# A hybrid mixer layer on eight cores: two products and the column fixes of the recurrent block move from GpSimd to VectorE

## The chip, the cores and the metric

The program runs on the 8 cores of one Trainium2 chip. Each core has a TensorE (PE in the rows), a VectorE (DVE), a ScalarE (ACT), a GpSimd (POOL) and a SyncE (SP) that issues most transfers. Cores 0 to 5 each make a sixth of 1024 latent tokens, cores 6 and 7 each half of 256 context tokens; all eight run the same instructions on their own data and never wait for each other. The metric is the device time of the slowest core in microseconds, the median of several executions.

## The reference

One layer of a trunk. A modulated norm and an input projection feed three mixers: a long convolution (Hyena), a Fourier mixer and a bidirectional recurrent block. Each mixer is projected to 1024 channels, the three are gated and added, projected, and a gated feed-forward follows. The change is in the recurrent block, which is, for each direction:

```python
r = sigmoid(xb @ w_r + b_r)
i = sigmoid(xb @ w_i + b_i)
log_a = -RG_C * r * softplus(-lam)
a = exp(log_a)
mult = sqrt(-expm1(2.0 * log_a))
if reset: mult[:, L - 1 if reverse else 0] = 1.0
h = scan(a, mult * (i * x))       # h_t = a_t h_(t-1) + b_t
...
y_c = ((h_f + h_b) * gelu(u_ry)) @ w_c
```

## The kernel before

All data is float32. Every engine has its own instruction stream, written by hand; streams meet only through semaphores, and an engine executes its stream strictly in order. Two lists of steps, PH1 and PH2, set the order: each engine walks the same list and emits what is its own in each step. PH1 makes the projections and the filters and stores them; PH2 (from about 440 us on) reads them back and runs the mixers; a feed-forward ends the program.

The recurrent block works on 8 tiles of 128 channels by 1024 tokens ("tile 0" to "tile 7" here), one per i in these steps of PH2:

- `rgG`: TensorE makes four gate products (L1054) in the PSUM ring A; ScalarE takes their sigmoids into `r_b` and `i_b` (L1266), those of `i_b` only when tile i-1 has been scanned (`rg_done`). GpSimd multiplies `i_b` by the input `xr`, for both directions (L855).
- `rgE`: ScalarE makes `a_b` (exp), `t_b` (tanh) and the square of `a_b` in `r_b` (L1276).
- `rgM`: VectorE makes `t_b` = (`r_b` + 1) * `t_b` for both directions (L1601); ScalarE takes the roots of both (L1280), behind a load of its function table.
- `rgT`: GpSimd waits for each root, mends one column of `t_b` (L867, L868) and for the second direction one of `a_b` (L863), and multiplies `i_b` by the root (L869).
- `rgS`: VectorE waits for those products (`b_made`), scans both directions (L1607) and makes this tile's part of `zc` (L1611, L1613); then `rg_done` counts.

Between these steps stand those of the Hyena branch. `vbe` and `vbo` are butterflies on VectorE (L187 to L199, on 128x256 tiles); `Ve` and `Vo` are TensorE's transforms of nine frequency bins (L1021) in the PSUM ring B, each multiplied on VectorE by a filter bin `k_in` (L1537, L1538) and put together on GpSimd (L847, L848) before VectorE may reuse its temporaries; `inv` and `ibf` go back to tokens, and `ibf` ends in `z_made`, for which the transfers of `fn_u` and so the steps `fc` wait; `tr` are transposes. `ry` and `g` are projections that TensorE makes in ring A between them. `ya`, `yb`, `yc` are the output products of the three branches in ring B, evicted by VectorE (L1623, L1626); `yc` needs all eight tiles.

Ring A and ring B are four PSUM banks each: TensorE may fill a fifth only when the first has been taken. `i_b` ends as the input of the scan. In PH2 the steps of three tiles stand like this:

```python
    s += [("rgG", 1), ("inv", 0), ("rgE", 1)] + fill(1) + [("rgM", 1), ("rgT", 1), ("ibf", 0)] + fill(8) + [("rgS", 1)]
...
    s += [("Ve", 0, 1), ("tr", 1, 0), ("rgT", 2), ("Vo", 0, 1)] + fill(2) + [("rgS", 2)]
...
    s += [("rgG", 7), ("rgE", 7), ("fc", 3), ("rgM", 7), ("rgT", 7), ("ya", 0), ("rgS", 7), ("fy", 0), ("yb", 0)]
```

Tiles 1, 4 and 5 have `rgT` right behind `rgM`, followed by butterflies (1, 4) or bin products (5); tile 7 has it right behind `rgM` and ahead of `ya`.

Of the kernel before, what the change touches and what calls it, by code (L numbers as in the profile page):

```python
# [11 lines left out]
ALU = mybir.AluOpType  # L12
# [5 lines left out]
LAT, CTX = 1024, 256  # L18
# [35 lines left out]
V_KEEP, V_RESET, V_MASK = V_ST + 2 * KD, V_ST + 2 * KD + 1, V_ST + 2 * KD + 2  # L54
# [431 lines left out]
def build_program(nc, dr):  # L486

    ctx = ExitStack()
    with ctx:
        def sem(name):  # L490
            return ctx.enter_context(nc.semaphore(name))
# [7 lines left out]
        vec = sb(ctx, "vec", [P, V_ALL])  # L499
# [84 lines left out]
        r_b, i_b, a_b, t_b = ([sb(mixers, f"{x}_b{d}", [P, L]) for d in range(2)] for x in "riat")  # L584
        xr = [sb(mixers, f"xr{s}", [P, L]) for s in range(2)]
# [19 lines left out]
        A = Ring(sem, "a", ps[0:4], a_order)  # L605
# [9 lines left out]
        xr_in, mats_in = [sem(f"xr_in{s}") for s in range(2)], sem("mats_in")  # L615
# [23 lines left out]
        k_used = sem("k_used")  # L639
        za_made = sem("za_made")  # L640
        a_made, m2_made, mroot_made = sem("a_made"), sem("m2_made"), sem("mroot_made")
        b_made, rg_done = sem("b_made"), sem("rg_done")
        merged_made, x1_made, sq2_made, root2_made, rstd2_made, h2_made = (
            sem("merged_made"), sem("x1_made"), sem("sq2_made"), sem("root2_made"), sem("rstd2_made"), sem("h2_made"))
        silu_made, act_made, down_done = sem("silu_made"), sem("act_made"), sem("down_done")
# [4 lines left out]
        tt, ts, stt = nc.vector.tensor_tensor, nc.vector.tensor_scalar, nc.vector.scalar_tensor_tensor  # L650
# [155 lines left out]
        @block.gpsimd  # L806
        def _(pool):
            own = Chain(pool, pool_step)
            ptt, pts = nc.gpsimd.tensor_tensor, nc.gpsimd.tensor_scalar

            for kind, i, *_ in PH1:
                if kind == "K":

                    part, parity = PARTS[i // 2 % 2], i % 2
                    if i == 8:

                        pool.wait_ge(kinv_made, 2)
                        pool.dma_start(kbias[:], dr["kbias"][1:2]).then_inc(kbias_in[1], 16)
                    for n, bins in enumerate(K_BANKS[parity]):
                        at = K_AT["K", i, n]  # L820
                        k = kst[at % KST][:, 0:len(bins), :]
                        SMALL.taken(pool, ("K", i, n))
                        dst = dr["k_s"][i // 4, bins[0]:bins[-1] + 1:2, :, part, :] if len(bins) > 1 else \
                            dr["k_s"][i // 4, bins[0]:bins[0] + 1, :, part, :]
                        pool.dma_start(dst.rearrange("f p c -> p f c"), k).then_inc(kst_stored[at % KST], 16)
                if kind in ("blk", "fn"):

                    w = WIDE_AT[kind, i]
                    WIDE.taken(pool, (kind, i))
                    dst = dr["fn_s"][i // 2, i % 2] if kind == "fn" else dr["u_s"][i]  # L830
                    pool.dma_start(dst, u_out[w % U_OUT][:]).then_inc(u_stored[w % U_OUT], 16)  # L831
            for s in range(KST):
                pool.wait_ge(kst_stored[s], 16 * len([u for u in K_UNITS if K_AT[u] % KST == s]))
            for s in range(U_OUT):
                pool.wait_ge(u_stored[s], 16 * len([u for u in wide_order if WIDE_AT[u] % U_OUT == s]))
            SMALL.all_taken(pool)
            pool.sem_inc(first_over, 1)

            for item in PH2:
                kind, i = item[0], item[1]  # L840
                if kind in V_BINS:

                    for f in V_BINS[kind]:
                        at = V_AT[i, item[2], f]
                        t1, t2 = product_parts(at)
                        pool.wait_ge(parts_made, at + 1)
                        own.loose(ptt(spec[:, 2 * f, :], t1[:, 0, :], t2[:, 1, :], ALU.subtract))  # L847
                        own(ptt(spec[:, 2 * f + 1, :], t1[:, 1, :], t2[:, 0, :], ALU.add))  # L848
                        pool.sem_inc(spec_made, 1)
                if kind == "rgG":  # L850
                    pool.wait_ge(xr_in[i % 2], 16 * (i // 2 + 1))
                    for d in range(2):
                        for t in range(2):
                            A.taken(pool, ("gate", i, 2 * d + 1, t))
                        own.loose(ptt(i_b[d][:], i_b[d][:], xr[i % 2][:], ALU.mult))  # L855
                if kind == "rgT":
                    own.settle()
                    for d in range(2):
                        pool.wait_ge(mroot_made, 2 * i + d + 1)
                        if d == 1:  # L860

                            last = a_b[d][:, CTX - 1:CTX]
                            own(ptt(last, last, vec[:, V_KEEP:V_KEEP + 1], ALU.mult))  # L863

                        first = 0 if d == 0 else CTX - 1
                        col = t_b[d][:, first:first + 1]
                        own(ptt(col, col, vec[:, V_KEEP:V_KEEP + 1], ALU.mult))  # L867
                        own(ptt(col, col, vec[:, V_RESET:V_RESET + 1], ALU.add))  # L868
                        ptt(i_b[d][:], i_b[d][:], t_b[d][:], ALU.mult).then_inc(b_made, 1)  # L869

        @block.tensor
        def _(pe):
# [437 lines left out]
        def _(dve):  # L1310
            own = Chain(dve, dve_step)
# [73 lines left out]
            for kind, i, *rest in PH1:  # L1385
# [48 lines left out]
                if kind == "bf":  # L1434
                    if i >= 2:

                        last = i - 2
# [18 lines left out]
                if kind == "ada":  # L1456

                    t = TILE[kind, i]
# [45 lines left out]
                if kind == "blk":  # L1504
# [4 lines left out]
                    if i < 8:  # L1509
                        col = V_HY + 4 * i  # L1510
                        own(stt(out[:, 1:L], src[:, 0:L - 1], vec[:, col:col + 1], out[:, 1:L], ALU.mult, ALU.add))
                        last = 2
                    else:
# [3 lines left out]
                        last = 3  # L1517
# [25 lines left out]
            for item in PH2:  # L1543
# [47 lines left out]
                if kind == "own":  # L1591
                    for c in range(2 * i, 2 * i + 2):
# [3 lines left out]
                        dve.sem_inc(B.free_sem(("own", c)), 1)  # L1596
                        dve.sem_inc(za_made, 1)
                if kind == "rgM":
                    for d in range(2):
                        dve.wait_ge(a_made, 2 * i + d + 1)  # L1600
                        stt(t_b[d][:], r_b[d][:], 1.0, t_b[d][:], ALU.add, ALU.mult).then_inc(m2_made, 1)  # L1601
                if kind == "rgS":
                    for d in range(2):
                        dve.wait_ge(b_made, 2 * i + d + 1)
                        step = slice(None) if d == 0 else slice(None, None, -1)
                        col = V_ST + d * KD + i
                        own(nc.vector.tensor_tensor_scan(t_b[d][:, step], a_b[d][:, step], i_b[d][:, step],  # L1607
                                                         vec[:, col:col + 1], ALU.mult, ALU.add))
                    own.add(ts(state[:, i, 0:1], t_b[0][:, CTX - 1:CTX], 1.0, None, ALU.mult))
                    own.add(ts(state[:, i, 1:2], t_b[1][:, 0:1], 1.0, None, ALU.mult))  # L1610
                    own(tt(zc[:, i, :], t_b[0][:, mine], t_b[1][:, mine], ALU.add))  # L1611
                    A.taken(dve, ("ry", i))
                    own(tt(zc[:, i, :], zc[:, i, :], ry_o[:, i, :], ALU.mult))  # L1613
                    dve.sem_inc(rg_done, 1)
# [206 lines left out]
```

## Time and profile before

| | us |
|---|---|
| three executions | 1024.46, 1026.26, 1052.26 |
| median | 1026.26 |
| the profiled execution, its own time | 1021.47 |
| its span on the slowest core, core 3 | 1019.7 |
| spans of cores 0 to 3 | 1008.4 to 1019.7 |
| spans of cores 4 to 7 | 994.0 to 1005.1 |

The mean granted TensorE clock was 0.862 to 0.888 of full speed on cores 0 to 3 and 0.907 to 0.933 on cores 4 to 7. A row of a timeline gives the start, the duration, the engine, the line of the kernel, the operation, what it writes and reads, and in brackets how long the engine had been idle and what it had waited for. A count such as x2 joins equal neighbours in one row.

### The profile page before, as it was taken

How to read it: one execution, taken by the hardware profiler on the slowest of the kernel's cores; microseconds unless marked ns; L12 is line 12 of the kernel's file. 1: busy time of each engine (PE TensorE's matmuls, PEld its weight loads, DVE VectorE, ACT ScalarE, POOL GpSimd, SP SyncE). 2: the span in 40 equal slices, each digit the busy share in tenths (PEclk: the TensorE clock that was granted, in tenths of full speed). 3: DMA queues.
4: the chain of work that ended last, by engine and by line, in shares of the span. 5: the costliest groups of instructions: out<-in, count | busy, mean ns of one | idle time of the engine just before them, and what ended most of it. 6: DMA issues, size and time to landing. Idle time of an engine off the chain costs nothing.

```text
span 1019.7 us, 11595 instructions; the slowest of 8 cores (994.0 to 1019.7 us)
## 1 busy us (share of the span) xinstructions
PE 911.1 (89%) x4380; PEld 769.9 (76%) x4380; DVE 625.6 (61%) x1052; ACT 298.7 (29%) x378; POOL 194.4 (19%) x209
## 2 busy tenths in 40 slices
PE   2238889999999979998999899999998998999994
PEld 0026567789897768886878778797766998999993
DVE  4888887798779988525659978679743522000002
ACT  5235121330331321214454615243475011000001
POOL 0000010010120010102442363841664000000000
PEclk9569788787889978887889878888898999999998
DMA  8691243345345343358615532238322675777772
GB/s 261 193 322 55 83 141 112 109 164 171 129 137 179 109 178 136 116 176 293 205 53 165 186 124 89 84 106 273 97 80 66 192 217 164 219 223 226 230 229 40
DMA packets 50365, 161.43 MB, mean 158 GB/s; under 512 B 6051, under 2 KB 10740, under 8 KB 49414
## 3 DMA queue, kind: packets, MB, share of 16 engines
q1 hardware_dynamic: 44454, 140.77, 44.5%
q0 software_dynamic: 5856, 19.93, 5.1%
q8 instruction: 35, 0.57, 0.3%
q14 instruction: 20, 0.16, 0.0%
HBM read 140.04 MB, written 20.63 MB: 158 GB/s over the span
## 4 chain that ended last, share of the span: by engine, by line
PE 60%; DVE 23%; DMA 6%; issue 4%; ACT 3%; POOL 2%; SPq 1%; DVEq 0%; ACTq 0%; POOLq 0%
PE ps L984 17%; PE ps L879 6%; PE ps L881 6%; PE ps L880 6%; PE ps L944 5%; PE ps L1108 5%; DMA raw<-in_weights 4%; PE ps L1021 4%; PE ps L1054 2%; DVE t_b L1607 2%; DVE ab L196 1%; DVE raw L1464 1%; PE ps L1044 1%; DVE spec L187 1%; DVE spec L190 1%
## 5 line engine op out<-in xcount | busy, mean ns | idle before, releaser
L879 PE MATMUL ps<-h_hi,w_hi 128*128 128x512 f32 x256 | 111.0, 434 | 23.5 <-DVE h_lo L1476 23.5
L984 PE MATMUL ps<-h,raw 128*128 128x171 f32 x704 | 108.0, 311 | 2.8 <-DVE h L1640 2.8
L881 PE MATMUL ps<-h_hi,w_lo 128*128 128x512 f32 x256 | 108.1, 422 | 0.0
L880 PE MATMUL ps<-h_lo,w_hi 128*128 128x512 f32 x256 | 108.0, 422 | 0.0
L984 PEld LDWEIGHTS ps<-h,raw 128*128 128x128 f32 x704 | 105.1, 192 | 3.4 <-issue 3.0
L984 PEld LDWEIGHTS ps<-h_own,raw 128*128 128x128 f32 x576 | 98.1, 216 | 4.5 <-issue 3.0
L984 PE MATMUL ps<-h_own,raw 128*128 128x171 f32 (+1 forms) x576 | 99.2, 341 | 2.5 <-ACT i_b L1266 1.6
L1655 DVE TENSOR_TENSOR acts<-acts,ps 128x171 f32<-128x171 f32 x22 | 7.3, 332 | 138.9 <-PE ps L984 138.9
L879 PEld LDWEIGHTS ps<-h_hi,w_hi 128*128 128x128 f32 x256 | 53.4, 209 | 40.1 <-issue 22.9
L831 POOL DMA_DIRECT2D scratch_u_s<-u_out x16 | 9.0, 561 | 332.5 <-DVE u_out L1518 332.5
L944 PE MATMUL ps<-ab,fwd 128*128 128x256 f32 x256 | 68.7, 431 | 0.0
L1021 PE MATMUL ps<-ab,fwd 128*128 128x256 f32 x256 | 68.3, 436 | 0.0
L1021 PEld LDWEIGHTS ps<-ab,fwd 128*128 128x128 f32 x256 | 56.7, 223 | 10.5 <-issue 0.3
L1054 PE MATMUL ps<-xr,r_mats 128*128 128x512 f32 x128 | 64.0, 659 | 0.0
L944 PEld LDWEIGHTS ps<-ab,fwd 128*128 128x128 f32 x256 | 56.0, 220 | 9.8
L881 PEld LDWEIGHTS ps<-h_hi,w_lo 128*128 128x128 f32 x256 | 53.3, 208 | 11.7
L880 PEld LDWEIGHTS ps<-h_lo,w_hi 128*128 128x128 f32 x256 | 53.4, 209 | 11.2
L1238 ACT ACTIVATE u_out<-ps,vec 128x1024 f32<-128x1024 f32 x16 | 19.3, 1203 | 145.5 <-PE ps L881 145.5
L1464 DVE SCALAR_TENSOR_TENSOR raw<-raw,c_row 128x1024 f32<-128x1024 f32 x48 | 57.1, 1220 | 7.1 <-DMA raw<-in_weights 6.5
L855 POOL TENSOR_TENSOR i_b<-i_b,xr 128x1024 f32<-128x1024 f32 x16 | 42.3, 2665 | 93.6 <-ACT i_b L1266 93.6
L1108 PE MATMUL ps<-acts,raw 128*128 128x171 f32 x352 | 54.3, 308 | 0.0
L1108 PEld LDWEIGHTS ps<-acts,raw 128*128 128x128 f32 x352 | 51.9, 190 | 0.0
(218 smaller groups left out, 1658.8 us busy)
## 6 DMA issues: line engine op xcount, KB each, us to landing
raw<-in_weights SPq DMA_DIRECT2D x194, 512.0 KB, 4.7
k_in<-scratch_k_s SPq DMA_DIRECT2D x36, 256.0 KB, 4.6
scratch_u_s<-u_out POOLq DMA_DIRECT2D x16, 512.0 KB, 3.9
scratch_k_s<-kst POOLq DMA_DIRECT2D x32, 256.0 KB, 6.6
x_in<-in_x SPq DMA_DIRECT2D x8, 512.0 KB, 10.6
u_in<-scratch_u_s SPq DMA_DIRECT2D x8, 512.0 KB, 5.9
xr<-scratch_u_s SPq DMA_DIRECT2D x8, 512.0 KB, 3.7
decay<-in_decay SPq DMA_DIRECT2D x2, 1024.0 KB, 12.2
```

The lines of the kernel that those rows point to most:

```text
L855: own.loose(ptt(i_b[d][:], i_b[d][:], xr[i % 2][:], ALU.mult))
L879: mm(out, w_pair[0], x_pair[0], start=first, stop=False)
L880: mm(out, w_pair[0], x_pair[1], start=False, stop=False)
L881: return mm(out, w_pair[1], x_pair[0], start=False, stop=last)
L944: ins = mm(out, fwd[:, f, w, :], ab1[:, DFT_ROWS[f"{name}{f}"], :], start=m == 0, stop=m == len(terms) - 1)
L984: ins = mm(ring.place(u)[:, 0:width], w_at(k), x_at(k), start=k == 0, stop=k == count - 1)
L1021: ins = mm(B.place(u)[:, part * HC:(part + 1) * HC], fwd[:, f, w, :], ab[:, DFT_ROWS[f"{name}{f}"], :], start=m == 0, stop=m == len(terms) ...
L1054: mm(A.place(u), r_mats[:, w, :], xr[i % 2][:, BANK * t:BANK * (t + 1)], start=True, stop=True).then_inc(A.done_sem(u), 1)
L1108: ins = mm(ps[4 + m // 2][:, m % 2 * 256:m % 2 * 256 + OWN], raw[t % RAW][:, m * P:(m + 1) * P], acts[j % 3][:], start=j == 0 and m % 2 == ...
L1238: fn(u_out[w % U_OUT][:], WIDE.place((kind, i)), ACT.Identity, bias=vec[:, bias:bias + 1], scale=vec[:, mid:mid + 1]).then_inc(tap1_made, 1)
L1464: stt(tile, tile, 1.0, c_row[:], ALU.mult, ALU.mult, accum_out=mod[:, i:i + 1]).then_inc(ada_used, 1)
L1607: own(nc.vector.tensor_tensor_scan(t_b[d][:, step], a_b[d][:, step], i_b[d][:, step], vec[:, col:col + 1], ALU.mult, ALU.add))
```

## The change

The steps `rgG` and `rgT` disappear from GpSimd's stream. VectorE makes the two products with `xr` at the start of `rgM`, ahead of the two `t_b` of that step, and gets a step `rgT` that waits for each root, mends the columns (one fused instruction instead of two for `t_b`) and makes the product with the root. The semaphore `b_made` goes: the scan is now behind its inputs on the same engine. The lists PH1 and PH2 are the same.

```diff
@@ -639,7 +639,7 @@
         k_used = sem("k_used")
         za_made = sem("za_made")
         a_made, m2_made, mroot_made = sem("a_made"), sem("m2_made"), sem("mroot_made")
-        b_made, rg_done = sem("b_made"), sem("rg_done")
+        rg_done = sem("rg_done")
         merged_made, x1_made, sq2_made, root2_made, rstd2_made, h2_made = (
             sem("merged_made"), sem("x1_made"), sem("sq2_made"), sem("root2_made"), sem("rstd2_made"), sem("h2_made"))
         silu_made, act_made, down_done = sem("silu_made"), sem("act_made"), sem("down_done")
@@ -847,26 +847,6 @@
                         own.loose(ptt(spec[:, 2 * f, :], t1[:, 0, :], t2[:, 1, :], ALU.subtract))
                         own(ptt(spec[:, 2 * f + 1, :], t1[:, 1, :], t2[:, 0, :], ALU.add))
                         pool.sem_inc(spec_made, 1)
-                if kind == "rgG":
-                    pool.wait_ge(xr_in[i % 2], 16 * (i // 2 + 1))
-                    for d in range(2):
-                        for t in range(2):
-                            A.taken(pool, ("gate", i, 2 * d + 1, t))
-                        own.loose(ptt(i_b[d][:], i_b[d][:], xr[i % 2][:], ALU.mult))
-                if kind == "rgT":
-                    own.settle()
-                    for d in range(2):
-                        pool.wait_ge(mroot_made, 2 * i + d + 1)
-                        if d == 1:
-
-                            last = a_b[d][:, CTX - 1:CTX]
-                            own(ptt(last, last, vec[:, V_KEEP:V_KEEP + 1], ALU.mult))
-
-                        first = 0 if d == 0 else CTX - 1
-                        col = t_b[d][:, first:first + 1]
-                        own(ptt(col, col, vec[:, V_KEEP:V_KEEP + 1], ALU.mult))
-                        own(ptt(col, col, vec[:, V_RESET:V_RESET + 1], ALU.add))
-                        ptt(i_b[d][:], i_b[d][:], t_b[d][:], ALU.mult).then_inc(b_made, 1)
 
         @block.tensor
         def _(pe):
@@ -1596,12 +1576,31 @@
                         dve.sem_inc(B.free_sem(("own", c)), 1)
                         dve.sem_inc(za_made, 1)
                 if kind == "rgM":
+                    dve.wait_ge(xr_in[i % 2], 16 * (i // 2 + 1))
+                    for d in range(2):
+                        for t in range(2):
+                            A.taken(dve, ("gate", i, 2 * d + 1, t))
+                        own.add(tt(i_b[d][:], i_b[d][:], xr[i % 2][:], ALU.mult))
                     for d in range(2):
                         dve.wait_ge(a_made, 2 * i + d + 1)
                         stt(t_b[d][:], r_b[d][:], 1.0, t_b[d][:], ALU.add, ALU.mult).then_inc(m2_made, 1)
+                if kind == "rgT":
+                    own.settle()
+                    for d in range(2):
+                        dve.wait_ge(mroot_made, 2 * i + d + 1)
+                        keep = vec[:, V_KEEP:V_KEEP + 1]
+                        if d == 1:
+
+                            last = a_b[d][:, CTX - 1:CTX]
+                            own.add(tt(last, last, keep, ALU.mult))
+
+                        first = 0 if d == 0 else CTX - 1
+                        col = t_b[d][:, first:first + 1]
+                        own(stt(col, col, keep, vec[:, V_RESET:V_RESET + 1], ALU.mult, ALU.add))
+                        own.add(tt(i_b[d][:], i_b[d][:], t_b[d][:], ALU.mult))
+                    own.settle()
                 if kind == "rgS":
                     for d in range(2):
-                        dve.wait_ge(b_made, 2 * i + d + 1)
                         step = slice(None) if d == 0 else slice(None, None, -1)
                         col = V_ST + d * KD + i
                         own(nc.vector.tensor_tensor_scan(t_b[d][:, step], a_b[d][:, step], i_b[d][:, step],
```

VectorE's stream at tile 1, whose steps are `inv`, `rgM`, `rgT`, `ibf`; L1582 is the eviction of `inv`, L187 the first butterfly. Before:

```order
L1582 TENSOR_TENSOR ab<-ps,kinv 128x256
L1582 TENSOR_TENSOR ab<-ps,kinv 128x512 x4
L1601 SCALAR_TENSOR_TENSOR t_b<-r_b,t_b 128x1024 x2
L187 TENSOR_TENSOR spec<-ab 128x768
L190 TENSOR_TENSOR spec<-ab 128x768
```

and now, where L1583 is the product with `xr`, L1599 and L1595 the columns and L1600 the product with the root:

```order
L1583 TENSOR_TENSOR i_b<-i_b,xr 128x1024 x2
L1586 SCALAR_TENSOR_TENSOR t_b<-r_b,t_b 128x1024 x2
L1599 SCALAR_TENSOR_TENSOR t_b<-t_b,vec 128x1
L1600 TENSOR_TENSOR i_b<-i_b,t_b 128x1024
L1595 TENSOR_TENSOR a_b<-a_b,vec 128x1
L1599 SCALAR_TENSOR_TENSOR t_b<-t_b,vec 128x1
L1600 TENSOR_TENSOR i_b<-i_b,t_b 128x1024
L187 TENSOR_TENSOR spec<-ab 128x768
```

Seven instructions have come between the eviction and the butterflies, and the first L1599 waits for ScalarE's root. At tile 7 VectorE's stream was

```order
L1613 TENSOR_TENSOR zc<-zc,ry_o 128x171
L1601 SCALAR_TENSOR_TENSOR t_b<-r_b,t_b 128x1024 x2
L1623 TENSOR_TENSOR merged<-ps,g_o 128x171 x8
L1607 SCALAR_TENSOR_TENSOR t_b<-a_b,vec,i_b 128x1024 x2
L1609 TENSOR_SCALAR state<-t_b 128x1
```

(L1607 is the pair of scans) and is now

```order
L1586 SCALAR_TENSOR_TENSOR t_b<-r_b,t_b 128x1024 x2
L1599 SCALAR_TENSOR_TENSOR t_b<-t_b,vec 128x1
L1600 TENSOR_TENSOR i_b<-i_b,t_b 128x1024
L1595 TENSOR_TENSOR a_b<-a_b,vec 128x1
L1599 SCALAR_TENSOR_TENSOR t_b<-t_b,vec 128x1
L1600 TENSOR_TENSOR i_b<-i_b,t_b 128x1024
L1622 TENSOR_TENSOR merged<-ps,g_o 128x171 x8
L1606 SCALAR_TENSOR_TENSOR t_b<-a_b,vec,i_b 128x1024 x2
```

so the eight evictions of `ya`, L1623 before and L1622 now, have moved behind the wait for the roots.

## Rows read from the trace of the kernel before

**Rows 1.** the page: its head, and the chain that ended last, by engine
```profile
span 1019.7 us, 11595 instructions; the slowest of 8 cores (994.0 to 1019.7 us)
...
PE 60%; DVE 23%; DMA 6%; issue 4%; ACT 3%; POOL 2%; SPq 1%; DVEq 0%; ACTq 0%; POOLq 0%
```

**Rows 2.** busy us by stretch: TensorE, weight loads, VectorE, ScalarE, GpSimd; granted clock
```profile
490.00:765.00 275.00, 269.07 (x1145) 215.90 (x1144) 210.25 (x328) 126.07 (x157) 136.30 (x133) 0.85 0.39 129
```

**Rows 3.** groups by line, VectorE, 440 to 800 us (busy, mean | idle)
```profile
L1607 DVE TENSOR_TENSOR_SCAN t_b<-a_b,vec,i_b 128x1024 f32<-128x1024 f32 x16 | 40.0, 2498 | 15.3 <-POOL i_b L869 13.7 <-DVE temps L1538 1.0
...
L1537 DVE TENSOR_TENSOR temps<-ps,k_in 128x512 f32<-128x512 f32 x36 | 24.9, 691 | 24.3 <-POOLq L849 15.5 <-DVE temps L1538 3.4 <-DMA k_in<-scratch_k_s 3.2
```

**Rows 4.** groups by line, GpSimd, 440 to 800 us
```profile
L855 POOL TENSOR_TENSOR i_b<-i_b,xr 128x1024 f32<-128x1024 f32 x16 | 42.3, 2665 | 93.6 <-ACT i_b L1266 93.6
...
L869 POOL TENSOR_TENSOR i_b<-i_b,t_b 128x1024 f32<-128x1024 f32 x16 | 38.4, 2398 | 1.3
...
L847 POOL TENSOR_TENSOR spec<-temps 128x256 f32<-128x256 f32 x36 | 29.7, 825 | 47.0 <-DVEq L1541 45.3 <-POOL spec L848 1.8
```

**Rows 5.** one line, L1382, a VectorE product (ns min, median, max)
```profile
L1382 DVE TENSOR_TENSOR w_lo<-raw,w_hi x20: 1212/1221/1226, 62.5 to 417.0; 128x1024 fp32r<-128x1024 f32 x20
```

**Rows 6.** timeline, VectorE, tile 1 (start us, us, ..., [idle before])
```profile
532.15 2.35 DVE L1601 SCALAR_TENSOR_TENSOR t_b<-r_b,t_b 128x1024 f32<-128x1024 f32 x2
...
538.57 2.57 DVE L187 TENSOR_TENSOR spec<-spec 128x256 f32<-128x256 f32 x1
...
541.06 0.41 DVE L190 TENSOR_TENSOR spec<-spec 128x256 f32<-128x256 f32 x1
...
542.07 2.57 DVE L187 TENSOR_TENSOR spec<-spec 128x256 f32<-128x256 f32 x1
```

**Rows 7.** timeline, GpSimd, tile 1
```profile
538.44 2.42 POOL L869 TENSOR_TENSOR i_b<-i_b,t_b 128x1024 f32<-128x1024 f32 x1
```

**Rows 8.** timeline, ScalarE, the roots of tiles 1, 5, 6, 7
```profile
535.98 2.00 ACT L1280 ACTIVATE t_b<-t_b 128x1024 f32<-128x1024 f32 x2
...
720.31 2.00 ACT L1280 ACTIVATE t_b<-t_b 128x1024 f32<-128x1024 f32 x2
...
757.53 2.00 ACT L1280 ACTIVATE t_b<-t_b 128x1024 f32<-128x1024 f32 x2
...
781.96 2.00 ACT L1280 ACTIVATE t_b<-t_b 128x1024 f32<-128x1024 f32 x2
```

**Rows 9.** timeline, TensorE, three starts after idle time
```profile
562.76 12.54 PE L984 MATMUL ps<-h_own,raw 128*128 128x171 f32 x80 [1.56 <-ACT i_b L1266]
...
710.48 5.90 PE L984 MATMUL ps<-fn_t,fn_u 128*128 128x342 f32 x16 [0.31 <-DMA fn_u<-scratch_fn_s]
...
780.79 7.98 PE L984 MATMUL ps<-x_o,raw 128*128 128x171 f32 x40 [4.96 <-ACT h_own L1283]
```

**Rows 10.** timeline, VectorE, tiles 2, 5 and 6
```profile
595.05 0.69 DVE L1537 TENSOR_TENSOR temps<-ps,k_in 128x512 f32<-128x512 f32 x1 [3.23 <-DMA k_in<-scratch_k_s]
...
717.93 2.36 DVE L1601 SCALAR_TENSOR_TENSOR t_b<-r_b,t_b 128x1024 f32<-128x1024 f32 x2
...
729.09 0.69 DVE L1537 TENSOR_TENSOR temps<-ps,k_in 128x512 f32<-128x512 f32 x1 [4.15 <-POOLq L849]
...
766.81 2.35 DVE L1607 TENSOR_TENSOR_SCAN t_b<-a_b,vec,i_b 128x1024 f32<-128x1024 f32 x1 [2.79 <-POOL i_b L869]
```

**Rows 11.** timeline, VectorE, first and fifth eviction of `ya`
```profile
781.48 0.33 DVE L1623 TENSOR_TENSOR merged<-ps,g_o 128x171 f32<-128x171 f32 x1
...
785.38 0.34 DVE L1623 TENSOR_TENSOR merged<-ps,g_o 128x171 f32<-128x171 f32 x1 [1.53 <-PE ps L984]
```

**Rows 12.** busy time by stretch, and TensorE's granted clock, around 783 us
```profile
780.80:783.40 2.60, 2.60 (x9) 2.60 (x10) 1.68 (x4) 2.59 (x3) 0.19 (x1) 0.50 0.00 0
...
785.30:789.00 3.70, 3.70 (x27) 3.70 (x27) 1.13 (x4) 0.00 (x0) 3.46 (x5) 1.00 0.67 237
```

**Rows 13.** timeline, GpSimd, tile 1 on core 5
```profile
511.61 12.23 POOL L867 TENSOR_TENSOR t_b<-t_b,vec 128x1 f32<-128x1 f32 x1 [9.85 <-ACT t_b L1280]
```

## The prediction

> **What bounds the kernel now.** I read the page first. The chain that ended last lies 60% on TensorE, 23% on VectorE and only 2% on GpSimd [rows 1], so what GpSimd does counts only through those who wait for it. Then the stretch in which the recurrent block runs, 490 to 765 us: there TensorE is busy 269 of 275 us at a granted clock of 0.85, VectorE 210 and GpSimd 136 [rows 2]. TensorE's busy time is modelled, so the reader should look for the places where it starts after an idle time. Three matter: 1.56 us behind ScalarE's sigmoid of `i_b`, which stands behind the scan of tile 1; 0.31 us behind the transfer of `fn_u`, which stands behind `ibf` of the second half; and 4.96 us behind an eviction by ScalarE, which stands behind the scan of tile 6 [rows 9]. So TensorE carries this stretch, and VectorE reaches the end at a few joints.
>
> VectorE pays for GpSimd in two ways. It waits openly: the scans 13.7 us for L869, the bin products 15.5 us for GpSimd's sums L849 [rows 3]. And it is held: a 128x256 butterfly takes 0.41 us at 541.06 but 2.57 us at 538.57 and 542.07, just as GpSimd's 2.42 us product of 538.44 runs [rows 6, 7]. Ten instructions of VectorE are held like this from tile 1 to tile 5, two in each, by 2.16 us each. The Trainium skill (SBUF — State Buffer, "Who interferes with whom") calls this an exclusive lock for VectorE instructions with two SBUF inputs; the rows agree, 2.57 us against 0.41.
>
> **What the change removes from VectorE.** The open scan waits, 13.7 us. Of the waits for GpSimd's sums, two long ones, in tiles 3 and 5: one is 4.15 us [rows 10], the other 4.36 by the same pattern; both came from GpSimd doing its root products between two bins, and fall back to the usual 0.44, so 7.6 us. The holds, 10 x 2.16 = 21.6 us. Together 42.9 us.
>
> **What it adds to VectorE.** 32 products of 128x1024. VectorE's like product takes 1.22 us [rows 5], and a pair ends 2.35 us after its start [rows 6], so one costs 1.13 to 1.22: 36 to 39 us. 24 column instructions; none of their fused form stands in the trace, so I bound one between nothing and the 0.41 us of a 128x256 butterfly, and take 0.25 with its wait, nearer the upper end because most of such a short instruction is fixed cost: 6 us, 0 to 10. Sum 42 to 45 us (36 to 49 at the ends), against 42.9 removed. On GpSimd 42.3 + 38.4 us go [rows 4], which ended nothing by themselves. So **VectorE's load does not change**; what changes is where in its stream the time lies, and that is worked out joint by joint on core 3.
>
> Tile 1: the pair of `t_b` starts at 532.15, and the butterflies of `ibf` follow at 534.4. Now the two `xr` products go ahead (2.3 us), so the pair ends at 536.7. ScalarE's first root cannot start before 535.98 in either kernel, since its queue and table load are ahead of it, and the two take 2.00 [rows 8]: ready 537.1 and 538.1. VectorE then mends a column and multiplies (to 538.6) and does it again (to 540.2). So `ibf` starts 5.8 us later, but its two held butterflies give back 4.3: **+1.5 us** at the scan of tile 1, and by the 1.56 us idle [rows 9] TensorE has no cover there.
>
> Tiles 2 and 3: the butterflies of tile 2 give back 4.3 against 2.3 for the `xr` products, so the +1.5 is worked off before TensorE next needs VectorE, at the transposes; I carry 0. `rgT` of tile 2 (2.9 us: two products and the columns) now stands on VectorE ahead of `Vo`, whose first bin waited 3.23 us for `k_in` [rows 10]: hidden by that transfer, and 2.9 if it landed early. In tile 3 it takes the place of the 4.36 us wait.
>
> Tile 4 is like tile 1: +2.3 for the `xr` products, +2.9 for `rgT` and no cover, -4.3: **+0.9 us** at `z_made`, hence at `fn_u`, for which TensorE waits already [rows 9].
>
> Tile 5: the butterflies give back 4.3, the `xr` products take 2.3, so the pair of 717.93 [rows 10] ends at 718.2; but ScalarE's roots still start at 720.31 [rows 8] and are ready at 721.4 and 722.3. `rgT` ends at 724.0, and the nine bins start 3.8 us later than their 720.2, but lose the 4.15 us wait in the middle down to 0.44. With the 0.9 above, **+1.0 us** at the scan of tile 5. (TensorE's `fc` in between is held up by 2 us for want of a bank, and stands again in front of the same joint.)
>
> Tile 6 is the clear gain. The roots start at 757.53 [rows 8], the first is ready at 758.6, and the second scan ran from 766.81 to 769.16 [rows 10]: 10.6 us. On VectorE it is column and product 1.5, columns and product 1.6, two scans 4.7, with small gaps 8.1: **-2.5 us**. The `xr` products of tiles 6 and 7 lie in VectorE's wait for ScalarE (cost 0; 2.3 if that wait were gone). TensorE's start at 780.79 is then 1.5 us earlier.
>
> Tile 7 takes it back. VectorE evicted `ya` from 781.48 on, while GpSimd waited for the roots [rows 11]. Now `rgT` stands ahead. The roots would start at 781.96 - 1.5 = 780.5 and be ready at 781.5 and 782.6; `rgT` ends near 784.7, and the first bank of ring B comes free at 785.2 instead of 781.9. TensorE makes the fourth product of `ya` as soon as `fc` is evicted, from 779.3 on, and stops until 785.2. After its idle 4.96 us it ran in the profile at a granted clock of 0.50, the 1.2 GHz level, and from 785.30 at 1.00 [rows 12]: its first two products took the 4.5 us from 780.79 to 785.3 (the second of them is evicted at 785.38 [rows 11]), the last three of the 7.98 us [rows 9] 1.16 each, so the slow start cost 2.2. Four products are left; with a second slow start they end at 785.2 + 4.7 + 2.2 = 792.1 instead of 788.8. **+3.3 us**, bounded by +1.1 without the slow start and +5 if tile 6 gave nothing. `fy`, `yb`, `yc` and the rest follow from there without another wait for VectorE, since the scan of tile 7 would end near 798 and `yc` starts past 801.
>
> **The sum.** +3.3 us on the profiled execution's 1021.47, so 1024.8. The median of the three shown is 1026.26, 4.8 above that execution; I put the same step on it: **1029.5 us**, no change that a measurement tells, which for this kernel takes about 2% (20 us).
>
> **Rivals.** *The freed VectorE comes through:* on core 5 one 128x1 column fix took 12.23 us on GpSimd, starved by back-to-back butterflies [rows 13], and its scans then waited longer. If no root wait shows, VectorE's own work on its path is 8 x (2.3 + 2.9) = 41.6, less the `xr` products of tiles 6 and 7 (4.6) and `rgT` of tile 2 (2.9), 34.1 against 42.9 removed: -8.8, or 1017.5. It needs VectorE to be what ends last from tile 0 to tile 7. For it: VectorE's wait at 729.09. Against it: the roots' own start times [rows 8], which VectorE does not set.
>
> *The holds stay:* GpSimd keeps 72 sums of 0.73 to 0.9 us [rows 4], with two SBUF inputs like the new products, and these now stand between bins in tiles 0, 3 and 5. Each product there, 6 in all with the scans behind them, may be held once, about 0.8 us, and in tile 2 2.9 us show if `k_in` lands early: +3.3 + 4.8 + 2.9 = +11: 1037. The Trainium skill (Perfetto Trace Analysis, "Optimizing Scalar/DVE Operations") warns of this, that shifting work between these two engines might not help since they share a read port. By that rule alone the step would be 0 plus the waits, 1026 to 1037; the 2.57 us of rows 6 show the port, not yet this pairing.
>
> *Root waits in every tile:* VectorE is strictly in order. Behind its new wait for the root stand the evictions that free ring B; TensorE stops at the fifth bank, for the 3.3 us above, and restarts at the 1.2 GHz level for another 2.2. If this happened in all eight tiles, 8 x 5.5 = 44, less 13.7 of scan waits, +30: 1056. It decides when more than about six tiles stop TensorE. Against it: in tiles 0, 2 and 3 five or nine bins lie between `rgM` and `rgT`, each with two products of 0.69 us [rows 3], longer than both roots.
>
> *It does not do what it says* has no room: the streams show the instructions moved.
>
> **How the numbers follow.** Forecast (1024 to 1034) 0.60; freed VectorE (1010 to 1024) 0.20; holds stay (1034 to 1045) 0.14; root waits everywhere 0.05; something faster than all of these 0.01. The range leaves out the lower third of the second case and the top of the third with all beyond, 0.07 and 0.09: 1014 to 1043. Faster by over 2% (below 1005.7) 0.02, within 2% 0.92, slower (above 1046.8) 0.06.
>
> **What would show it.** No VectorE butterfly of 2.5 us left; L1600 at 1.2 us; a wait of VectorE for ScalarE's root (L1280) ahead of L1599 in tiles 1, 5, 6 and 7, none in 0, 2, 3; scans without a wait; tile 6 from first root to last scan in about 8.1 us; the first eviction of `ya` some 4 us behind `rgM`, and TensorE idle between the fourth and fifth product of `ya` at a clock of 0.5 afterwards. I am wrong if TensorE stops in tiles where it did not, or if `ya` is not held.

## Result: 4.1% slower on the first chip, under 1% on others

| first measurement | us |
|---|---|
| before, four executions | 1024.46, 1026.26, 1051.5, 1052.26 |
| after, four executions | 1065.81, 1066.18, 1066.58, 1068.27 |
| after, median | 1066.38 |
| ratio, with 95% interval | 1.041 (1.036 to 1.046) |

The ratio leaves out the two executions of the kernel before that ended at 1051 and 1052; with them it would be 1.026. Forecast were 1029.5 and a range up to 1043.

The page of the profiled execution after (1066.58 us), head and chain, for [rows 1]. The span grew by 45 us. The chain could be followed back over 39% of it only, so its shares can't be set beside those of before; in that last part TensorE has 30 of the 39.

```profile
span 1064.6 us, 11573 instructions; the slowest of 8 cores (1034.2 to 1064.6 us)
...
PE 30%; DVE 6%; ACT 1%; DMA 1%; issue 1%; SPq 0%; DVEq 0%; ACTq 0%
```

Where the time lies is seen by cutting the slowest core of each kernel at two marks, the last instruction of tile 0's scan step (`zc` times `ry_o`) and the last eviction of `yc`:

| | before, core 3 | after, core 4 | difference |
|---|---|---|---|
| start to end of tile 0 | 521.1 | 519.1 | -2.0 |
| tiles 1 to 7 and `yc` | 300.0 | 317.5 | +17.5 |
| output projection and feed-forward | 198.6 | 228.0 | +29.4 |

The largest part lies behind the change, in 22 equal groups of 48 products that no step of the change touches. Busy time by stretch in the middle of them, first core 3 of the kernel before, then cores 3 and 4 of the kernel after (columns as in [rows 2], counts in brackets, the granted clock third from the end):

```profile
880.00:960.00 80.00, 80.00 (x552) 80.00 (x551) 3.99 (x12) 3.76 (x12) 0.00 (x0) 1.00 0.77 226
```
```profile
core 3: us, PE busy (x) PEld busy (x) DVE busy (x) ACT busy (x) POOL busy (x), PEclk, DMA share, GB/s
880.00:960.00 80.00, 80.00 (x552) 80.00 (x551) 4.00 (x12) 3.54 (x12) 0.00 (x0) 1.00 0.74 226
core 4: us, PE busy (x) PEld busy (x) DVE busy (x) ACT busy (x) POOL busy (x), PEclk, DMA share, GB/s
880.00:960.00 80.00, 80.00 (x458) 80.00 (x457) 2.99 (x9) 3.06 (x10) 0.00 (x0) 0.81 0.55 189
```

TensorE is 100% busy in all three, at 1.00 or at 0.81; in 80 us it makes 552 products or 458. The 22 x 48 = 1056 products of the feed-forward take 1056 x 80/552 = 153.0 us at the one and 184.5 us at the other: 31.4 us, close to the 29.4. In this execution cores 2 and 3 stand at 1.00 and the other six at 0.81; in the profiled execution of the kernel before all eight stood at 1.00 in this stretch. Behind the last `yc` cores 2 and 3 took 200.7 and 200.1 us, the six others 222.4 to 228.2, the eight cores of the kernel before 195.9 to 201.0: what this part lost goes with the level. Why the level fell was not to be read from these two traces, and the experiments turn on it.

In the block itself the trace on core 3 answers most of the prediction's signs. The stretch of [rows 2], here to a little past tile 6 and so 15 us longer: GpSimd falls from 136 to 57 us, VectorE rises from 210 to 228, and the clock is 0.82 instead of 0.85. From the end of tile 0 to the end of tile 6, the same work in both, VectorE is busy 193.7 us before and 203.8 after.

```profile
490.00:780.00 290.00, 281.96 (x1150) 223.10 (x1149) 227.93 (x381) 131.96 (x163) 56.75 (x72) 0.82 0.36 116
```

VectorE's groups by line, 490 to 800 us, for [rows 3]: the scans (L1606) wait for nothing but VectorE itself, and the bins (L1517) wait 7.0 us for GpSimd's sums instead of 15.5, but now 9.2 for TensorE, which was not among the three largest waits before.

```profile
L1606 DVE TENSOR_TENSOR_SCAN t_b<-a_b,vec,i_b 128x1024 f32<-128x1024 f32 x16 | 40.0, 2500 | 1.8 <-DVE temps L1518 1.0
L1517 DVE TENSOR_TENSOR temps<-ps,k_in 128x512 f32<-128x512 f32 x36 | 24.9, 692 | 19.3 <-PE ps L1001 9.2 <-POOLq L849 7.0 <-DVE temps L1518 3.0
...
L1600 DVE TENSOR_TENSOR i_b<-i_b,t_b 128x1024 f32<-128x1024 f32 x16 | 20.6, 1286 | 0.5
...
L1599 DVE SCALAR_TENSOR_TENSOR t_b<-t_b,vec 128x1 f32<-128x1 f32 x16 | 4.3, 269 | 5.0 <-ACT t_b L1260 3.8 <-DVE temps L1518 0.8 <-DVE vt L1539 0.3
```

VectorE's timeline in tile 0 and tile 1, for [rows 6]. In tile 1 the wait for the root is 0.37 us, and the butterfly that was held for 2.57 takes 0.42. In tile 0 GpSimd's last sum still runs, and the first product takes 1.72 instead of 1.23:

```profile
506.81 1.72 DVE L1600 TENSOR_TENSOR i_b<-i_b,t_b 128x1024 f32<-128x1024 f32 x1
...
528.38 2.35 DVE L1583 TENSOR_TENSOR i_b<-i_b,xr 128x1024 f32<-128x1024 f32 x2
530.65 2.35 DVE L1586 SCALAR_TENSOR_TENSOR t_b<-r_b,t_b 128x1024 f32<-128x1024 f32 x2
533.38 0.22 DVE L1599 SCALAR_TENSOR_TENSOR t_b<-t_b,vec 128x1 f32<-128x1 f32 x1 [0.37 <-ACT t_b L1260]
...
540.50 0.42 DVE L187 TENSOR_TENSOR spec<-spec 128x256 f32<-128x256 f32 x1
```

Behind the scan of tile 3 TensorE stops where it did not stop on this core before. It is at `inv` while VectorE is in the two scans, and waits 3.04 us until VectorE evicts; on cores 4 to 7 the kernel before has the same stop, 2.2 to 3.4 us long.

```profile
649.61 5.53 DVE L1606 TENSOR_TENSOR_SCAN t_b<-a_b,vec,i_b 128x1024 f32<-128x1024 f32 x2 [0.33 <-DVE temps L1518]
```
```profile
656.63 1.22 PE L1012 MATMUL ps<-spec,inv 128*128 128x256 f32 x2 [3.04 <-DVE ab L1562]
```

Tile 5, VectorE and then TensorE, for [rows 10]: VectorE waits 1.52 us for the root, so the bins start late; TensorE finds no free bank for 2.73 us, makes `fc` later, and VectorE waits 4.35 us for TensorE, two bins behind the place where the 4.15 us wait for GpSimd had been.

```profile
717.65 0.22 DVE L1599 SCALAR_TENSOR_TENSOR t_b<-t_b,vec 128x1 f32<-128x1 f32 x1 [1.52 <-ACT t_b L1260]
...
733.16 0.69 DVE L1517 TENSOR_TENSOR temps<-ps,k_in 128x512 f32<-128x512 f32 x1 [4.35 <-PE ps L1001]
```
```profile
722.02 1.34 PE L1001 MATMUL ps<-ab,fwd 128*128 128x256 f32 x4 [2.73 <-DVEq L1519]
723.84 7.18 PE L964 MATMUL ps<-fn_t,fn_u 128*128 128x342 f32 x16 [0.48 <-DVEq L1519]
```

Tile 7, VectorE, TensorE and the clock by stretch, for [rows 9, 11, 12]: the first eviction of `ya` (L1622) stands behind the root's products, TensorE stops for 3.61 us between the fourth and the fifth product of `ya`, and runs on at 0.50, the 1.2 GHz level, and then at 0.81.

```profile
785.80 0.22 DVE L1599 SCALAR_TENSOR_TENSOR t_b<-t_b,vec 128x1 f32<-128x1 f32 x1 [1.57 <-ACT t_b L1260]
...
787.51 1.22 DVE L1600 TENSOR_TENSOR i_b<-i_b,t_b 128x1024 f32<-128x1024 f32 x1
788.77 0.34 DVE L1622 TENSOR_TENSOR merged<-ps,g_o 128x171 f32<-128x171 f32 x1
```
```profile
779.91 5.79 PE L964 MATMUL ps<-x_o,raw 128*128 128x171 f32 x32
789.31 7.00 PE L964 MATMUL ps<-x_o,raw 128*128 128x171 f32 x32 [3.61 <-DVEq L1623]
```
```profile
789.30:791.50 2.20, 2.19 (x8) 2.20 (x9) 1.01 (x3) 0.00 (x0) 0.00 (x0) 0.50 0.00 0
...
792.50:796.00 3.50, 3.50 (x22) 3.50 (x21) 0.67 (x2) 0.00 (x0) 0.00 (x0) 0.81 0.42 119
```

### The profile page after: what moved, and what is told of

The parts are those of the page before. It is cut to its first block and busy times, and to the rows that moved or that the text cites. A ratio compares the mean times of both kernels' runs of the same rounds, so it can differ in the third digit from the quotient of the medians.

```text
span 1064.6 us, 11573 instructions; the slowest of 8 cores (1034.2 to 1064.6 us)
## 1 busy us (share of the span) xinstructions
PE 955.6 (90%) x4380; PEld 810.9 (76%) x4380; DVE 647.2 (61%) x1108; ACT 299.1 (28%) x378; POOL 95.9 (9%) x137
## 5 line engine op out<-in xcount | busy, mean ns | idle before, releaser
L964 PE MATMUL ps<-h,raw 128*128 128x171 f32 x704 | 126.5, 348 | 2.8 <-DVE h L1639 2.8
L964 PEld LDWEIGHTS ps<-h,raw 128*128 128x128 f32 x704 | 123.4, 221 | 3.4 <-issue 3.0
L964 PEld LDWEIGHTS ps<-h_own,raw 128*128 128x128 f32 x576 | 102.0, 223 | 2.8 <-DMA raw<-in_weights 1.2
L964 PE MATMUL ps<-h_own,raw 128*128 128x171 f32 (+1 forms) x576 | 102.8, 350 | 0.9 <-DMA raw<-in_weights 0.9
L1034 PE MATMUL ps<-xr,r_mats 128*128 128x512 f32 x128 | 67.1, 686 | 0.0
L1088 PE MATMUL ps<-acts,raw 128*128 128x171 f32 x352 | 63.6, 343 | 0.0
L861 PEld LDWEIGHTS ps<-h_hi,w_lo 128*128 128x128 f32 x256 | 53.9, 211 | 11.7
L1088 PEld LDWEIGHTS ps<-acts,raw 128*128 128x128 f32 x352 | 61.1, 218 | 0.0
L1286 ACT ACTIVATE acts<-ps 128x171 f32<-128x171 f32 x22 | 6.9, 313 | 168.6 <-PE ps L964 168.6
L1034 PEld LDWEIGHTS ps<-xr,r_mats 128*128 128x128 f32 x128 | 27.8, 218 | 33.5 <-issue 33.0
```

The costliest lines, as they stand in the source:

```text
L861: return mm(out, w_pair[1], x_pair[0], start=False, stop=last)
L964: ins = mm(ring.place(u)[:, 0:width], w_at(k), x_at(k), start=k == 0, stop=k == count - 1)
L1034: mm(A.place(u), r_mats[:, w, :], xr[i % 2][:, BANK * t:BANK * (t + 1)], start=True, stop=True).then_inc(A.done_sem(u), 1)
L1088: ins = mm(ps[4 + m // 2][:, m % 2 * 256:m % 2 * 256 + OWN], raw[t % RAW][:, m * P:(m + 1) * P], acts[j % 3][:], start=j == 0 and m % 2 == ...
```

## Experiments

**Both kernels again, and each half of the change, on a second chip.** The theories: the clock of TensorE made the loss (A), or VectorE's new waits (B). Two kernels without an edit, and two halves: in one the `rgT` step stays on GpSimd, in the other the products with `xr`.

```diff
 input product only, VectorE's rgM:
+    tt(i_b[d][:], i_b[d][:], xr[i % 2][:], ALU.mult).then_inc(bx_made, 1)
 GpSimd's rgT, unchanged but for:
+    pool.wait_ge(bx_made, 2 * i + d + 1)
```
```diff
 root product only, GpSimd's rgG stays:
+    ptt(i_b[d][:], i_b[d][:], xr[i % 2][:], ALU.mult).then_inc(bx_made, 1)
 VectorE's rgT as in the change, and ahead of it:
+    dve.wait_ge(bx_made, 2 * i + d + 1)
```

> The kernel before, once more, for the spans and granted clocks of its single cores. Theory A (clock): the 41 us are mostly TensorE's granted clock, which fell to 0.81 in the feed-forward on six cores of the changed kernel and stayed at 1.00 there in the kernel before; the same fall should then be seen on some cores of the kernel before too, as executions of 1051 us with cores of 0.82 to 0.85, and cores at a mean clock of 0.90 or more should end at 994 to 1008. Theory B (waits): the changed kernel loses its time by VectorE's new waits; no core of the kernel before should pass 1030 at any clock.

> The changed kernel, once more, for its single cores. Theory A (clock): cores at a mean clock of 0.90 or more end at 993 to 1010, as those of the kernel before do, within 5 us; cores near 0.82 to 0.85 end at 1060 to 1068; nearly every execution has one core of the second kind, so the slowest core stays at 1066. Theory B (waits): at equal mean clock a core of the changed kernel is 20 us or more behind one of the kernel before.

> Only the products with xr on VectorE; the root's products and column fixes stay on GpSimd. Theory A (clock): which half does it is not fixed by waits; a core's span follows its mean clock as in the two kernels, and the slowest is either near 1025 or near 1060, not a sum of the halves. Theory B (waits): the root waits are gone from VectorE, so this half costs at most 5 us: 1021 to 1030.

> Only the root's products and the column fixes on VectorE; the products with xr stay on GpSimd. Theory A (clock): as for the other half, 1025 or 1060 by the clock of the slowest core. Theory B (waits): this half holds the new waits for the root and nearly the whole loss, 1055 to 1066.

| second chip | median us | ratio to before (95%) |
|---|---|---|
| before again | 1039.6 | 1.002 (1.000 to 1.004) |
| after again | 1046.1 | 1.008 (1.005 to 1.010) |
| input product only | 1041.0 | 1.003 (1.001 to 1.005) |
| root product only | 1048.2 | 1.008 (1.004 to 1.012) |

Here the change costs 0.8%. The kernel before ran at 1037.05 (32 runs). In the feed-forward both kernels have the same clock, 0.85 on the slowest core (core 5 of before, then core 4 of after):

```profile
880.00:960.00 80.00, 80.00 (x478) 80.00 (x478) 3.32 (x10) 3.13 (x10) 0.00 (x0) 0.85 0.63 196
```
```profile
880.00:960.00 80.00, 80.00 (x478) 80.00 (x478) 3.33 (x10) 3.12 (x10) 0.00 (x0) 0.85 0.62 196
```

So neither theory held in its numbers: in the profiled executions no core fell to 0.81 for the whole feed-forward as A has it, and cores of 0.89 in the mean ended at 1020 to 1028; and B's 20 us at equal clock shrink to 8. What stays of B is that the root's products carry nearly all of it. Single executions ended later, with the lowest core of one die at 0.79 to 0.82 in the mean, where no other execution went below 0.83: three of 44 of the unchanged kernel (1056.7, 1060.9, 1067.6), two of 14 with the input product only (1054), one of 9 with the root product only (1074.6), and none of the 12 with the whole change. The joints, at nearly equal clock (0.85 to 0.86 in the mean of this stretch), as the mean over the eight cores of the time between the ends of tiles (the last `zc` of each), us:

| end of tile to end of tile | before | after | input only | root only |
|---|---|---|---|---|
| 0 to 1 | 41.0 | 42.0 | 43.4 | 43.0 |
| 1 to 2 | 46.8 | 45.5 | 44.8 | 46.8 |
| 2 to 3 | 49.3 | 48.8 | 49.5 | 48.8 |
| 3 to 4 | 40.6 | 41.4 | 42.0 | 39.7 |
| 4 to 5 | 44.6 | 46.7 | 42.7 | 49.0 |
| 5 to 6 | 24.1 | 21.4 | 24.1 | 21.5 |
| 6 to 7 | 24.9 | 31.8 | 24.6 | 31.5 |
| 7 to last `yc` | 29.0 | 28.9 | 29.0 | 29.0 |
| sum | 300.3 | 306.5 | 300.1 | 309.3 |

The 1.003 of the input product alone is not in these joints (300.1 against 300.3). Most of it is no effect of the edit: the unchanged kernel, run once more, came out at 1.002 itself, and 1.4 us are left between the two medians. By the same offset the change costs 6 us against "before again" and 8 against the 32 runs. Tile 7 is seen on TensorE, core 5 of before and then of after: the 64 products of `ya` run through, or stop for 4.18 us in the middle.

```profile
768.42 11.40 PE L984 MATMUL ps<-x_o,raw 128*128 128x171 f32 x64
```
```profile
762.54 6.02 PE L964 MATMUL ps<-x_o,raw 128*128 128x171 f32 x32
772.74 7.48 PE L964 MATMUL ps<-x_o,raw 128*128 128x171 f32 x32 [4.18 <-DVEq L1623]
```

**The order of the steps, and zeros in the feed-forward, on a third chip.** Two versions of the changed kernel in another order, and both kernels with the feed-forward's input multiplied by zero (its outputs are then not the layer's). The diffs of the lists show only the part that moves. The "2.3 GFLOP" in one expectation is wrong: 171 tokens x 1024 x 2816 x 3 products x 2 are 3.0; nothing hangs on it.

```diff
 ya first:
-("rgM", 7), ("rgT", 7), ("ya", 0), ("rgS", 7)
+("rgM", 7), ("ya", 0), ("rgT", 7), ("rgS", 7)
 roots late, besides:
-("rgM", 1), ("rgT", 1), ("ibf", 0)] + fill(8) + [("rgS", 1)]
+("rgM", 1), ("ibf", 0)] + fill(8) + [("rgT", 1), ("rgS", 1)]
 (and rgT 4 and 5 likewise from behind rgM to ahead of rgS)
```
```diff
 zeros, in both kernels:
-ts(h2[:, k, :], h2[:, k, :], mod[:, 3 * KD + k:3 * KD + k + 1], None, ALU.add).then_inc(h2_made, 1)
+ts(h2[:, k, :], h2[:, k, :], 0.0, None, ALU.mult).then_inc(h2_made, 1)
```

> The changed kernel with the evictions of ya ahead of the root's products in tile 7, nothing else. On the chip of the last four runs the changed kernel lost 8 us (1046 against 1037), and from the end of tile 6 to the last eviction of yc the mean of its cores took 6.7 us longer, with TensorE waiting 4.2 us for the first eviction of ya. If that joint is the loss where both kernels run at one clock, this gives back 6 to 7 us: 1039 to 1041 beside 1037, and no wait of TensorE for ya of over 1 us. If the loss is spread over VectorE's other root waits: 1044 to 1046.

> Besides, the root's products of tiles 1, 4 and 5 right ahead of the scans instead of ahead of butterflies and bins. The joints of tiles 1, 4 and 5 cost 1.0, 0.8 and 2.1 us in the mean of the cores, those of tiles 2, 3 and 6 gave 1.3, 0.5 and 2.6. If the waits are the reason, 2 to 4 us below the version with ya ahead alone, 1035 to 1038, at or just under the kernel before. If VectorE's work itself is the load, no gain from the order: 1039 to 1041.

> The kernel before with the normalised input of the feed-forward multiplied by zero, so that its 2.3 GFLOP of products run on zeros: same instructions, other numbers. If TensorE's level of 0.81 to 0.89 there comes from what the products draw, the level rises to 1.00 on all cores, and a group of 32 and 16 products falls to 4.7 and 2.3 us; the time falls by some 20 to 25 us here. If it depends on how busy TensorE is alone, nothing changes: 1037.

> The changed kernel with the same zeros. With the feed-forward at 1.00 in both kernels their difference is what the recurrent block itself costs: if the loss of the first measurement was the feed-forward's clock, this is 6 to 10 us above the kernel before with zeros, on any chip. If the change costs 20 us or more without that clock, the clock was not the reason.

| third chip (before: 1028.3) | median us | ratio to before (95%) | end of tile 0 to last `yc`, mean of the cores |
|---|---|---|---|
| ya first | 1030.9 | 1.0025 (1.000 to 1.005) | 297.6 |
| roots late | 1029.4 | 0.998 (0.995 to 1.002) | 295.8 |
| before, zeros | 1006.8 | 0.979 (0.974 to 0.983) | 297.7 |
| after, zeros | 1014.6 | 0.986 (0.981 to 0.992) | 302.2 |

Moving `ya` ahead takes the change from 1.008 (on the second chip) to 1.0025, 5 to 6 us of the 8. On this chip the change itself ran only with zeros in the feed-forward, which leaves the block as it is: from 302.2 us the block falls to 297.6. The stop between the products of `ya` is gone. It does not give all: VectorE's scan of tile 7 is now later, and the evictions of `yb` stand behind it (TensorE, core 5):

```profile
762.01 11.51 PE L964 MATMUL ps<-x_o,raw 128*128 128x171 f32 x64
...
783.52 4.91 PE L964 MATMUL ps<-zb,raw 128*128 128x171 f32 x32 [1.90 <-DVEq L1623]
```

With the root products of tiles 1, 4, 5 and 7 late the loss is gone (0.998). It is no measurable gain either.

With zeros the level is 1.00 on all cores of both kernels, as on core 5 of before:

```profile
880.00:960.00 80.00, 80.00 (x551) 80.00 (x551) 3.66 (x11) 3.76 (x12) 0.00 (x0) 1.00 0.75 225
```

The same instructions, and 21 us less (1006.8 against 1028.3): the level there hangs on the numbers that are multiplied, not only on how busy the engine is. The Trainium skill (TensorE: Matmul & The Clock Gate, Part 1) tells of a peak-current limiter that takes the whole die to 13/16 once three of its cores run dense matmuls, and that all-zero operands don't trip it. The zeros and the 0.81 agree (13/16 is 0.8125). The first chip does not agree on the rest: all eight cores of the kernel before ran at 1.00 through this stretch, and of the changed kernel cores 2 and 3 ran at 1.00 beside 0 and 1 at 0.81. The difference of the two kernels with zeros, 7.7 us, is the change's own price without that clock. One of the four executions of after with zeros ended at 1053.4, with cores 0 to 3 at 0.84 to 0.86 in the mean instead of the 0.91 to 0.92 of the profiled one; it has no trace, and what slowed it, with zeros in the feed-forward, is open. The six of the fifth chip, below, ended at 1011 to 1016.

**Does the change lower the clock?** Theory A in a second form, that the change provokes the lower level, against C, that chip and execution do it in either kernel. Before, after and "roots late" on a fourth chip; before, after and after with zeros on a fifth. The kernels are those above; the intervals are from resampling the runs of each.

> The kernel before, on a further chip or one seen before. The chip of the first measurement held TensorE in the feed-forward at 1.00 or 0.81 for 100 us and more; two other chips moved it between levels for a mean of 0.85 to 0.89 in both kernels. Theory A (the change provokes the level): where the clock holds such levels, most executions of this kernel have no core at 0.81 in the feed-forward and end at 1020 to 1027. Theory C (the chip provokes it, by chance in either kernel): as many executions of this kernel as of the changed one fall, to 1050.

> The changed kernel on the same chip. Theory A: 1060 to 1068 in nearly every execution where the clock holds its levels; theory C: 1030 to 1034 in about as many executions as the kernel before has near 1025, and 1058 to 1068 in the others. Where the clock only moves about a mean, as on the two chips before, both theories say 0.7 to 0.8% over the kernel before.

> The version with all root products right ahead of their scans and ya ahead, beside the two others on one chip. By its joints 1.9 us under the kernel before (295.8 us from tile 0 to the last yc, against 297.7), 0.998 of it; where the clock holds its levels, theory A lets it fall like the changed kernel, 1055 to 1062, if having the products on VectorE is what provokes the level, and stay at 1020 to 1027 if TensorE's stop at ya is; theory C as for the others.

> The kernel before on one more chip, for its single cores and the level of TensorE in the feed-forward. Theory C (the level belongs to chip and execution): its executions have a core at 0.81 there as often as those of the changed kernel. Theory A (the change provokes it): this kernel stays at 1.00 where the changed one falls.

> The changed kernel on the same chip. Theory C: 6 to 8 us over the kernel before, as on three chips so far, whatever the level. Theory A: where the kernel before stands at 1.00 in the feed-forward, 30 us and more over it.

> The changed kernel with zeros in the feed-forward, on the same chip: 1.00 there on every core and the end near 1012 to 1015 in each execution, if nothing but the feed-forward's level makes the executions of one kernel differ by 30 us.

| | before | after | after/before | roots late | after, zeros |
|---|---|---|---|---|---|
| fourth chip, median us | 1052.0 | 1058.4 | 1.006 (1.004 to 1.009) | 1051.5 | |
| fifth chip, median us | 1026.8 | 1034.1 | 1.007 (1.004 to 1.010) | | 1013.1 |
| fourth chip, end of tile 0 to last `yc`, mean of the cores | 299.1 | 305.6 | | 301.7 | |
| fifth chip, the same | 295.4 | 299.4 | | | 300.6 |

On the fourth chip the kernel before does by itself what only the changed one had done in the first profiles: cores 0 to 3 are at 0.81 through the feed-forward, cores 4 to 7 at 1.00 (cores 0 and 4), and end at 1050.4 and 992.4. The changed kernel's profile has the same levels on the same cores, and in all eight executions of either kernel cores 4 to 7 ended by 1008.

```profile
core 0: us, PE busy (x) PEld busy (x) DVE busy (x) ACT busy (x) POOL busy (x), PEclk, DMA share, GB/s
880.00:960.00 80.00, 80.00 (x458) 80.00 (x458) 3.33 (x10) 2.81 (x9) 0.00 (x0) 0.81 0.60 189
...
core 4: us, PE busy (x) PEld busy (x) DVE busy (x) ACT busy (x) POOL busy (x), PEclk, DMA share, GB/s
880.00:960.00 80.00, 80.00 (x552) 80.00 (x551) 3.66 (x11) 3.71 (x12) 0.00 (x0) 1.00 0.77 226
```

In the profile of "roots late" there cores 6 and 7 are at 0.81 too and end at 1028.0 and 1022.6, while in its other seven executions they end at 987 to 1003: the level changes from one execution of a kernel to the next.

On the fifth the kernel before ran in the time it had on the first, near 1026, and the changed one at 1034, not 1066. Both stood at 0.87 to 0.93 in the feed-forward there, not at 1.00 as on the first, so the case that A speaks of was not met. One of eight executions of the unchanged kernel ended at 1055.0, with cores 4 to 7 at 0.83 to 0.85 in the mean instead of the 0.90 to 0.93 of the profiled one. So on the three chips where both kernels have a profile of it the change did not move the level of the feed-forward, and on all four it cost 6 to 8 us: C stands where it could be tried.

The chip of the first measurement did not come up again, so whether the change tips the level there is **open**. Against chance there speaks that all four executions after ended at 1066 to 1068, while three of five of before, the profiled one among them, ended below 1027; if six late ones fall among nine by chance, all four after are late in one case of eight, an estimate. And even the slower two of before, at 1052, leave 14 us to them, not 7. For C there speaks that an end near 1066 is not the changed kernel's own: the unchanged one ended at 1063.8, 1065.9 and 1067.8 in three of 19 executions on the fourth chip. And in the first measurement itself those cores of the changed kernel that had 0.91 to 0.93 in the mean ended at 993 to 1002, where cores of the kernel before with 0.91 to 0.93 ended at 994 to 1005.

## Why the prediction was wrong

- **The step that failed** is "`fy`, `yb`, `yc` and the rest follow from there without another wait", and with it the scaling of the sum by the one profiled execution: the speed of all that follows was taken as given. TensorE's idle time behind `yc` is the same in both, 4.9 us, but the same products took 29 us longer on the slowest core. Of the block's 17.5 us the joints explain 4.0 to 6.5, going by the other chips; the rest, 11 to 13 by difference, is only in part shown to be the clock, which stood at 0.93 from 720 to 800 us before and at 0.80 from 665 to 800 after, on core 3. On the fourth chip, on cores 0 to 3 at 0.82 to 0.84 in both kernels, the unchanged block took 304.7 us in the mean, against 300.1 on cores 0 to 3 of the first at 0.87, and the changed one 312.2, on core 1 318.5. So the lower level is worth some 5 us in the unchanged block, the change costs 7.5 there, and some 5 of the 17.5 stay open. The speed of what follows had no term and no rival. The table of times before already held 1052.26 beside 1024.46; with that spread of 28 the range would have reached 1057, and still not 1066.
- **The sum of the joints** was +3.3; where both kernels had about the same clock it measured +6.2, +4.5 (zeros), +6.5 and +4.0 on four chips. The whole kernel was 6 to 8 us slower there, within 2% of before, as forecast.
- **Tile 7** had the right place and mechanism and was sized too small: from the end of tile 6 to the last `yc` 4.8 us were forecast (from -1.5 to +3.3), and 5.3 to 6.8 measured where both kernels had about the same clock (60.7 against 53.9 on the second chip).
- **Tile 6**: -2.5 forecast, -2.7 measured (21.4 against 24.1).
- **Tile 5** was mis-sized: by its scan +1.0 was forecast and +2.2 measured on the second chip, nearly all of it inside tile 5 (+0.4 to +3.7 on the other three, of it +1.6 to +2.0 inside tile 5). The lost wait of 4.15 us for GpSimd came back as one of 4.35 for TensorE: `fc`, which the forecast let stand in front of the same joint, now ran late, and its 7.18 us were 5.79 before.
- **Tiles 1 to 4**, on the second chip: +1.5 forecast for tile 1, 1.1 measured, and it was worked off in tiles 2 and 3 (-1.3, -0.6); tile 4 +0.9 and 0.9.
- **VectorE's signs**: waits for the root in tiles 1, 5, 6 and 7 only (0.37, 1.52, 0.32 and 1.57, the 3.8 us of L1599), no held butterfly, no scan that waits. The holds of the second rival came in tiles 0 and 3, 0.5 us on the first product and 0.4 on the column ahead of it. The Trainium skill's lock (SBUF — State Buffer, "Who interferes with whom") holds for this pairing too, at this price.
- **"Root waits in every tile"** gave 1056, nearest to the measured time of all cases, but by luck: it is refuted, as TensorE's stops for VectorE of over 1 us on core 3 are three, behind the scan of tile 3 (3.04), in tile 5 (2.73) and in tile 7 (3.61), not eight, and the first is no wait for a root. Of the prediction's two signs of being wrong one came with it: TensorE stopped at `inv`, where it had not on that core.

## What to carry to other kernels

Before pricing joints, cut the profile into stretches, read the granted clock of each and ask what the slowest core would take at the other level that the runs show; spread between executions of the kernel before is a term of the forecast and of its range. A step that gains a wait on an in-order engine belongs right ahead of its reader, behind the evictions that free PSUM banks. Taking load off an engine that ended nothing was worth nothing by itself: here the best order with the change equals the kernel before.

## What was not expected of the hardware

TensorE's granted clock in one and the same stretch of 100% busy products had means between 0.81 and 1.00, by chip, core and execution, worth up to 31 us of 1020; operands of zero put it at 1.00 on every core. Neighbouring cores (0 and 1, 2 and 3, and so on) had the same mean there in the profiles of both kernels, to 0.01 by the two digits shown, while the two pairs of a die could differ by 0.19.
